# Who reads the MLP's transposed input rows out of PSUM: from VectorE to ScalarE, at the end of each output step

## The chip, the cores and the metric

The kernel is one program on 1 core of a Trainium2 chip. The metric is the time of one execution on the device, in microseconds (us), as the median of several runs.

## The reference, cut to what matters

The program computes one layer of an encoder on x of 2048 rows by 1024 columns, float32: two kinds of attention write their results side by side into `mix`, and then the part follows in which the change lies.

```python
x = x + g1 * jnp.einsum('bsm,md->bsd', mix, w_out[l])

h2 = rmsnorm(x, norm2_g[l]) * (1.0 + sc2) + sh2
ff = jnp.einsum('bsf,fd->bsd',
                jnp.square(jax.nn.relu(jnp.einsum('bsd,df->bsf', h2, w_ff1[l]))), w_ff2[l])
x = x + g2 * ff
return rmsnorm(x, final_g)
```

`mix` is, in four of its eight column groups of 128, also normalised for each head (`subln_g`) before it meets `w_out`.

## The kernel before, in words

The program runs one stage after the other: the input projection and index scores, attention, and `output_mlp` (line 1038). The last has three parts. The **output steps** compute `x1 = x + g1 * (mix @ w_out)` and `h2`, the input of the MLP. The two others are the MLP's first and second products (the matmuls into `m_ps` at L2053 and L2070).

The output steps go over 16 tiles of 128 rows. The stage is a pipeline written out by hand: `steps` (line 1184) runs `step(t)` for t from -2 to 17 on every engine. t = 4 to 11 are a hardware loop, two steps to a round; the others are unrolled, and from t = 12 on each engine also has some work for the MLP ahead of its step (`early`). Each engine executes its own list in order, and semaphores tie the lists together. What step t contains on each engine, in its order there:

- **TensorE** (line 1991): 8 transposes of `mix` of tile t+1 into the PSUM tile `mps` (L1998), then the 48 matmuls of tile t into `ops` (L2011), then 8 transposes of the normalised rows `xn` of tile t-1 into `hps` (L2021). Every float32 product is three matmuls, of a high and a low part.
- **ScalarE** (line 1415): the high part of the transposed `mix` of tile t+1, `mt_hi`, out of `mps` (L1422, L1424); the sum of squares of `x1` of tile t-1 (L1428) and its root (L1430); the sums of squares of four heads of `mix` of tile t+2 (L1434) and their root (L1438).
- **VectorE** (line 1600): `h2` of tile t-2 out of `hps`, 8 instructions of 128 x 128 with a scale and a shift for each partition (L1625); the low part `mt_lo` (L1632, L1635); `x1` of tile t-1 (L1643, L1644; the name `x` in the rows); the variance (L1649); the heads' maxima (L1654 to L1656); `xn` (L1659, L1662); and the rest of the head norm up to the scaled `mix` of tile t+2 (L1665 to L1676).
- **SyncE** issues the loads of `mix` and `x` and the stores of `x1` and `h2`.

`hps`, `mps` and `xn` are single buffers. TensorE writes the transposes of tile t-1 into `hps` only when `h2` of tile t-2 has been read out of it:

```python
                        pe.wait_ge(s_xn, t)
                        if there(t - 2):
                            pe.wait_ge(s_hu, t - 1)
                        for k in range(KT):
                            tr = nc.tensor.transpose(hps[:, k * P:(k + 1) * P], xn[:, k * P:(k + 1) * P], keep.ident[:])
                        tr.then_inc(s_ht, 1)
```

`s_hu` is counted up by the last instruction that reads `hps`; `s_ht` by the last transpose into it. SyncE waits on `s_hu` too, before it stores `h2`.

After the steps the MLP begins. Its first product, `product(0, 0)`, stands in TensorE's list at t = 16 between the matmuls of tile 15 and the transposes of tile 15. It needs a split of the first block of `h2` into a high part (`h_hi`, L1454, ScalarE) and a low part (`h_low`, L1691, VectorE), named `m_h` in the rows. Six more such blocks are split after the last step, with sums (`h_sums`) between them.

Of the kernel before, what the change touches and what calls it, by code (L numbers as in the profile page):

```python
# [27 lines left out]
ALU = mybir.AluOpType  # L28
ACT = mybir.ActivationFunctionType
AX = mybir.AxisListType  # L30

P = 128
SEQ = 2048
DM = 1024
KT = DM // P
# [1002 lines left out]
def output_mlp(nc, keep, scr, x, subln_g, w_out, w_ff1, w_ff2, final_g, out):  # L1038
# [13 lines left out]
    with ExitStack() as ctx:  # L1052
# [3 lines left out]
        def sem(name):  # L1056
            return ctx.enter_context(nc.semaphore(name))
# [29 lines left out]
        with ExitStack() as zero:  # L1087
            def sb0(name, shape, dt=F32):
                return zero.enter_context(nc.sbuf_tensor(name, shape, dt))
# [10 lines left out]
            h2 = sb0("h2", [P, 2, KT, P])  # L1100
# [10 lines left out]
        hps = ctx.enter_context(nc.psum_tensor("hps", [P, DM], F32))  # L1111
# [24 lines left out]
        s_ht = sem("s_h2_transposed")  # L1136
        s_hu = sem("s_h2")
        s_xo = [sem(f"s_x1_stored{n}") for n in range(2)]
        s_so = [sem(f"s_h2_stored{n}") for n in range(2)]
# [40 lines left out]
        def there(tile, least=0):  # L1180

            return not isinstance(tile, int) or least <= tile < NB
# [40 lines left out]
        with nc.Block(no_gpsimd_drain=True) as block:  # L1223
# [183 lines left out]
            def _(act):  # L1407
# [7 lines left out]
                def step(t, slot):  # L1415
                    other = 1 - slot
                    if there(t + 1):
                        act.wait_ge(s_mt, t + 2)
                        if there(t - 1):
                            act.wait_ge(s_o, t)  # L1420

                        nc.scalar.activation(mt_hi[:, other, 0:4], mps[:, 0:512].rearrange("p (k t) -> p k t", k=4),  # L1422
                                             ACT.Copy, scale=gcol[:, 1:2])
                        nc.scalar.activation(mt_hi[:, other, 4:KT], mps[:, 512:DM].rearrange("p (k t) -> p k t", k=4),  # L1424
                                             ACT.Copy).then_inc(s_mh, 1)
                    if there(t - 1):
                        act.wait_ge(s_x1, t)
                        nc.scalar.activation(ojunk[:], x1[:, other], ACT.Square, accum_out=oss[:, 0:1]).then_inc(s_ss, 1)  # L1428
                        act.wait_ge(s_var, t)
                        nc.scalar.activation(oss[:, 2:3], oss[:, 1:2], ACT.Sqrt).then_inc(s_std, 1)  # L1430
                    if there(t + 2):
                        act.wait_ge(s_hs, t + 3)
                        for h in range(4):
                            q = nc.scalar.activation(ojunk[:, h * P:(h + 1) * P], mix[:, slot, h * P:(h + 1) * P],  # L1434
                                                     ACT.Square, scale=st[:, 1, h:h + 1], accum_out=st[:, 4, h:h + 1])
                        q.then_inc(s_sq, 1)
                        act.wait_ge(s_q, t + 3)
                        nc.scalar.activation(st[:, 6:8, :], st[:, 4:6, :], ACT.Sqrt).then_inc(s_r, 1)  # L1438


                def h_hi(half, j):
# [62 lines left out]
                def early(t):  # L1504
# [7 lines left out]
                    if t == NB:  # L1512
                        h_hi(0, P_A11)

                steps(act, step, weights, early)
                h_hi(0, P_S1)
                h_hi(0, P_S2)
# [72 lines left out]
            def _(dve):  # L1590
# [12 lines left out]
                def step(t, slot):  # L1603
# [12 lines left out]
                        ins.then_inc(s_vx, 1)  # L1616
                        dve.wait_ge(s_vx, (t - 1) * X1_OPS + n[1])

                    if there(t - 2):

                        dve.wait_ge(s_ht, t - 1)
                        if there(t - 2, 2):
                            dve.wait_ge(s_so[slot], (t - 2 - slot) * 8)
                        for k in range(KT):
                            last = nc.vector.tensor_scalar(h2[:, slot, k, :], hps[:, k * P:(k + 1) * P],  # L1625
                                                           keep.cols[:, 2, k:k + 1], keep.cols[:, 3, k:k + 1],
                                                           ALU.mult, ALU.add)
                        last.then_inc(s_hu, 1)
                    if there(t + 1):

                        dve.wait_ge(s_mh, t + 2)
# [143 lines left out]
                def early(t):  # L1775
# [6 lines left out]
                    if t == 15:  # L1782
                        w1_low(0, 3)
                        w1_sum3(0)
                        sum_s1(0)

                steps(dve, step, weights, early)
                h_low(0, P_S1)
                sum_s3(0)
# [1031 lines left out]
```

## Time and profile before

| | |
|---|---|
| median of 3 runs | 3734.43 us (3731.29 to 3735.11) |
| the profiled execution's own time | 3733.07 us |
| its span in the profile | 3731.0 us |
| TensorE matmul busy | 3262.2 us, 87% |
| VectorE busy | 2533.6 us, 68% |
| ScalarE busy | 1840.9 us, 49% |
| output steps, first transpose of tile 0 into `hps` to the last of tile 15 | 2248.6 to 2441.8 us |

The span is the time from the first to the last recorded work, and the profiled execution's own time is 2.07 us longer. An engine's busy share is an average over all stages. In the stage of the change the rows are read in order of time instead: a row gives its start, its duration, the engine, the line and what it writes from what. In square brackets stands how long the engine sat idle before it and what ended that. A row with x8 merges 8 instructions in a row.

### The profile page before, as it was taken

The page shows a single profiled execution, that of the slowest core. Times are in us where ns is not written, and L with a number is a line of the kernel's source. Part 1 is how long each engine was busy: PE and PEld are TensorE (multiplying, and loading weights), DVE is VectorE, ACT ScalarE, POOL GpSimd, SP SyncE. Part 2 cuts the span into 40 slices and gives each one's busy share as a digit, 9 for nine tenths or more (in the row PEclk, how much of TensorE's full clock was granted, in tenths as well). Part 3 has the DMA queues.
Part 4 walks back from the last instruction along what each step waited for, and adds up shares of the span by engine and source line. Part 5 has one row for each costly group of instructions (what it writes and reads, how often), then busy time and mean ns, then how long its engine had stood idle before and what let it go on. Part 6 is the DMA issues. An engine that isn't in the chain of part 4 may idle for free. (4 is left out here: it accounts for less than half of the span.)

```text
span 3731.0 us, 45018 instructions
## 1 busy us (share of the span) xinstructions
PE 3262.2 (87%) x15808; PEld 2619.8 (70%) x15808; DVE 2533.6 (68%) x4792; ACT 1840.9 (49%) x3059; POOL 370.9 (10%) x587
## 2 busy tenths in 40 slices
PE   3797888899796799878889979979989999999999
PEld 2676666777684577756667758858868887888877
DVE  5542588877792567776766537778888775565676
ACT  2310577777772688778876653332232222322233
POOL 0010011110100100000000000001211110000131
PEclk7898989899896799989889989989999999999999
DMA  6354333322334432111101024645454445664565
GB/s 204 101 195 140 103 99 96 96 88 76 97 99 152 142 105 76 42 50 32 45 28 36 24 89 158 214 151 166 153 172 146 150 150 206 231 225 152 193 212 209
DMA packets 334617, 475.95 MB, mean 128 GB/s; under 512 B 29056, under 2 KB 218704, under 8 KB 333984
## 3 DMA queue, kind: packets, MB, share of 16 engines
q1 hardware_dynamic: 285936, 308.29, 26.3%
q0 software_dynamic: 48464, 164.88, 12.4%
q8 instruction: 123, 2.02, 0.2%
q14 instruction: 94, 0.77, 0.1%
HBM read 316.07 MB, written 156.98 MB: 127 GB/s over the span
## 5 line engine op out<-in xcount | busy, mean ns | idle before, releaser
L2053 PE MATMUL m_ps<-m_h,w_hi 128*128 128x512 f32 x1792 | 563.0, 396 | 40.6 <-DVE m_h L1691 21.0
L2053 PEld LDWEIGHTS m_ps<-m_h,w_hi 128*128 128x128 f32 x1792 | 342.0, 191 | 115.9 <-DVE m_h L1691 30.3
L904 DVE SCALAR_TENSOR_TENSOR rank<-spare,iw,rank 128x1024 f32<-128x1024 f32 (+5 forms) x330 | 332.1, 1021 | 71.9 <-ACT spare L833 66.2
L2070 PE MATMUL m_ps<-w_hi,a_hi 128*128 128x512 f32 x896 | 350.8, 391 | 12.0 <-DVE w_lo L1899 8.9
L2053 PE MATMUL m_ps<-m_h,w_lo 128*128 128x512 f32 x896 | 353.9, 395 | 0.0
L2070 PE MATMUL m_ps<-w_lo,a_hi 128*128 128x512 f32 x896 | 350.2, 391 | 0.0
L2070 PE MATMUL m_ps<-w_hi,a_lo 128*128 128x512 f32 x896 | 350.2, 391 | 0.0
L833 ACT ACTIVATE spare<-isps 128x1024 f32<-128x1024 f32 (+5 forms) x352 | 280.5, 813 | 116.8 <-PE isps L801 83.2
L801 PE MATMUL isps<-ki,iq_hi 128*128 128x512 f32 (+3 forms) x608 | 239.9, 395 | 92.2 <-ACT spare L833 68.1
L2613 ACT ACTIVATE pt<-tps 128x512 f32<-128x512 f32 (+1 forms) x432 | 233.5, 573 | 110.9 <-PE tps L2552 54.9
L2552 PE MATMUL tps<-ident,probs 128*128 128x128 f32 x1632 | 238.0, 286 | 43.0 <-DVE probs L2768 26.2
L2552 PEld LDWEIGHTS tps<-ident,probs 128*128 128x128 f32 x1632 | 189.7, 146 | 94.9 <-DVE probs L2768 34.4
L2601 ACT ACTIVATE probs<-probs,stat 128x128 f32<-128x128 f32 (+15 forms) x192 | 231.3, 1205 | 45.9 <-DVE stat L2758 45.6
L2749 DVE CUSTOM_DVE_ANT_0 probs<-sps,bias 128x1024 f32<-128x1024 f32 (+7 forms) x176 | 165.8, 962 | 126.9 <-PE tps L2552 72.3
L840 ACT ACTIVATE below<-rank,tk 128x640 int8<-128x640 f32 (+9 forms) x210 | 228.9, 1091 | 39.0 <-DVE tk L933 35.9
L1490 ACT ACTIVATE a_hi<-a_lo 128x2048 fp32r<-128x2048 f32 x56 | 107.4, 1917 | 283.4 <-DMA a_lo<-dram_aop 283.4
L801 PE MATMUL isps<-ki,iq_lo 128*128 128x512 f32 (+3 forms) x608 | 229.7, 386 | 0.0
L819 PE MATMUL r_ps<-ht_hi,r_w_hi 128*128 128x512 f32 x544 | 220.5, 405 | 7.4 <-DVE r_ev_lo L964 4.4
L1896 DVE TENSOR_TENSOR a_lo<-a_lo,a_hi 128x2048 fp32r<-128x2048 f32 x56 | 140.6, 2511 | 121.8 <-ACT a_hi L1490 121.7
L801 PEld LDWEIGHTS isps<-ki,iq_hi 128*128 128x128 f32 x608 | 121.2, 199 | 142.9 <-ACT spare L833 52.6
L819 PE MATMUL r_ps<-ht_lo,r_w_hi 128*128 128x512 f32 x544 | 217.5, 400 | 0.0
L819 PE MATMUL r_ps<-ht_hi,r_w_lo 128*128 128x512 f32 x544 | 216.1, 397 | 0.0
(281 smaller groups left out, 7055.8 us busy)
## 6 DMA issues: line engine op xcount, KB each, us to landing
w_raw<-in_w_ff SPq DMA_DIRECT2D x136, 512.0 KB, 5.5
dram_aop<-a_out POOLq DMA_DIRECT2D x224, 256.0 KB, 2.6
a_lo<-dram_aop SPq DMA_DIRECT2D x56, 1024.0 KB, 5.4
ada_w<-in_w_ada POOLq DMA_DIRECT2D x16, 1024.0 KB, 8.1
q_hi<-dram_proj_hi SPq DMA_DIRECT2D x128, 128.0 KB, 3.0
q_lo<-dram_proj_lo SPq DMA_DIRECT2D x128, 128.0 KB, 3.1
iq_hi<-dram_proj_hi SPq DMA_DIRECT2D x224, 64.0 KB, 2.4
iq_lo<-dram_proj_lo SPq DMA_DIRECT2D x224, 64.0 KB, 2.5
```

The source lines that it names most:

```text
L801: mm = nc.tensor.matmul(sps[:, job.n % 2, a:b], q[:, job.unit % IQU, job.head % 2, :], ki[:, job.c * SCH + a:job.c * SCH + b], start=part ...
L819: mm = nc.tensor.matmul(ps[:, job.n % 4, :], a[:, i % 2, job.part, :], b[:, job.g, job.part, :], start=job.part == 0 and m == 0, stop=job. ...
L833: nc.scalar.activation(spare[:, job.n % 2, 0:job.width], sps[:, job.n % 2, 0:job.width], ACT.Relu).then_inc(s_relu, 1)
L840: nc.scalar.activation(below[:, q, 0:length].bitcast(I8), ranks[job.k % 3][:, 0:length], ACT.Sign, bias=tk[:, q, TK_NT:TK_NT + 1], accum_o ...
L904: nc.vector.scalar_tensor_tensor(out=dst, in0=got, scalar=w, in1=dst, op0=ALU.mult, op1=ALU.add).then_inc(s_acc, 1)
L1896: nc.vector.tensor_tensor(s_lo[:, c % RING], s_lo[:, c % RING].bitcast(F32), s_hi[:, c % RING].bitcast(F32), ALU.subtract).then_inc(c_sl, 1)
L2053: mm = nc.tensor.matmul(ps[:, b], w[:, m % WOPS, k, :], hop[:, j, h, :, k, :], start=fresh and k == 0 and i == 0, stop=k == KH - 1 and i == 2,
L2070: mm = nc.tensor.matmul(ps[:, t], a[:, c % RING, k, t * P:(t + 1) * P], w[:, c % RING, k, :], start=first and i == 0, stop=last and i == 2 ...
L2552: tr = nc.tensor.transpose(tps[:, job.turn % TR, (2 * kk + hh) * P:(2 * kk + hh + 1) * P], probs[:, g.heads[hh] % 4, (job.first + kk) * P: ...
L2601: nc.scalar.activation(row, row, ACT.Exp, bias=stat[:, job.hm % 8, 2:3], scale=slope, accum_out=stat[:, job.hm % 8, 3:4]).then_inc(s_exp, 1)
L2613: nc.scalar.activation(pt[:, job.slot % PT, 0:width], tps[:, job.of.turn % TR, 0:width], ACT.Copy).then_inc(s_te, 1)
L2749: nc.vector.tensor_tensor_reduce(out=row[:, job.c * SCH:job.c * SCH + job.width], in0=sps[:, job.score.n % 2, 0:job.width], in1=add, scale ...
```

## The change

The 8 instructions that read `hps` leave VectorE, where they were the first work of a step, and are issued on ScalarE as activations `Identity` with the same scale and shift, as the last work of the step. The waits move with them, and so does the count on `s_hu`.

```diff
@@ ScalarE, step(t, slot)
                         q.then_inc(s_sq, 1)
                         act.wait_ge(s_q, t + 3)
                         nc.scalar.activation(st[:, 6:8, :], st[:, 4:6, :], ACT.Sqrt).then_inc(s_r, 1)
+                    if there(t - 2):
+                        act.wait_ge(s_ht, t - 1)
+                        if there(t - 2, 2):
+                            act.wait_ge(s_so[slot], (t - 2 - slot) * 8)
+                        for k in range(KT):
+                            last = nc.scalar.activation(h2[:, slot, k, :], hps[:, k * P:(k + 1) * P], ACT.Identity,
+                                                        scale=keep.cols[:, 2, k:k + 1], bias=keep.cols[:, 3, k:k + 1])
+                        last.then_inc(s_hu, 1)
@@ VectorE, step(t, slot)
-                    if there(t - 2):
-
-                        dve.wait_ge(s_ht, t - 1)
-                        if there(t - 2, 2):
-                            dve.wait_ge(s_so[slot], (t - 2 - slot) * 8)
-                        for k in range(KT):
-                            last = nc.vector.tensor_scalar(h2[:, slot, k, :], hps[:, k * P:(k + 1) * P],
-                                                           keep.cols[:, 2, k:k + 1], keep.cols[:, 3, k:k + 1],
-                                                           ALU.mult, ALU.add)
-                        last.then_inc(s_hu, 1)
                     if there(t + 1):
 
                         dve.wait_ge(s_mh, t + 2)
```

The lists of the engines show where the work comes to stand. ScalarE's list of step t = 12 before (x is `x1`, h is `h2`, `hps` holds the transposes):

```order
L1422 ACTIVATE mt_hi<-mps,gcol 128x512 [waits s_out_products,s_mix_transposed]
L1424 ACTIVATE mt_hi<-mps 128x512
L1428 ACTIVATE junk,ss<-x 128x1024 [waits s_x1]
L1430 ACTIVATE ss<-ss 128x1 [waits s_x1_variance]
L1434 ACTIVATE junk,st<-mix,st 128x128 [waits s_head_scale]
L1434 ACTIVATE junk,st<-mix,st 128x128 x3
L1438 ACTIVATE st<-st 128x8 [waits s_quotient]
L1466 ACTIVATE w_hi<-w_raw 128x512 [waits s_w1_in0]
```

The same stretch of ScalarE's list after the change:

```order
L1422 ACTIVATE mt_hi<-mps,gcol 128x512 [waits s_out_products,s_mix_transposed]
L1424 ACTIVATE mt_hi<-mps 128x512
L1428 ACTIVATE junk,ss<-x 128x1024 [waits s_x1]
L1430 ACTIVATE ss<-ss 128x1 [waits s_x1_variance]
L1434 ACTIVATE junk,st<-mix,st 128x128 [waits s_head_scale]
L1434 ACTIVATE junk,st<-mix,st 128x128 x3
L1438 ACTIVATE st<-st 128x8 [waits s_quotient]
L1444 ACTIVATE h<-hps,cols 128x128 [waits s_h2_stored0,s_h2_transposed]
L1444 ACTIVATE h<-hps,cols 128x128 x7
L1474 ACTIVATE w_hi<-w_raw 128x512 [waits s_w1_in0]
```

The eight reads of `hps` come behind the root of the heads (L1438) and ahead of the next step. No table load is added.

ScalarE's list around the end of the steps (t = 16 and 17) before; m_h are the parts of the MLP's input:

```order
L1454 ACTIVATE m_h<-m_h 128x2048 [waits s_h_in0,s_out_products]
L1428 ACTIVATE junk,ss<-x 128x1024 [waits s_x1]
L1430 ACTIVATE ss<-ss 128x1 [waits s_x1_variance]
L1454 ACTIVATE m_h<-h_sums 128x2048 [waits s_h_sums,s_out_products] x2
L1454 ACTIVATE m_h<-m_h 128x2048 [waits s_h_in2,s_out_products]
```

And after the change:

```order
L1462 ACTIVATE m_h<-m_h 128x2048 [waits s_h_in0,s_out_products]
L1428 ACTIVATE junk,ss<-x 128x1024 [waits s_x1]
L1430 ACTIVATE ss<-ss 128x1 [waits s_x1_variance]
L1444 ACTIVATE h<-hps,cols 128x128 [waits s_h2_stored0,s_h2_transposed]
L1444 ACTIVATE h<-hps,cols 128x128 x7
L1444 ACTIVATE h<-hps,cols 128x128 [waits s_h2_stored1,s_h2_transposed]
L1444 ACTIVATE h<-hps,cols 128x128 x7
L1462 ACTIVATE m_h<-h_sums 128x2048 [waits s_h_sums,s_out_products] x2
L1462 ACTIVATE m_h<-m_h 128x2048 [waits s_h_in2,s_out_products]
```

The reads of tiles 14 and 15 now stand ahead of the second split (`m_h<-h_sums`). TensorE's and SyncE's lists keep their order.

## Rows read from the trace of the kernel before

**Rows 1.** The page's part 1: engine, busy us, share of the span, instructions
```profile
PE 3262.2 (87%) x15808; PEld 2619.8 (70%) x15808; DVE 2533.6 (68%) x4792; ACT 1840.9 (49%) x3059; POOL 370.9 (10%) x587
```

**Rows 2.** Windows: stretch, length, busy (instructions) of PE, PEld, DVE, ACT, POOL, PEclk, DMA, GB/s
```profile
2248.65:2400.86 152.21, 152.21 (x769) 128.45 (x768) 118.73 (x310) 52.89 (x167) 0.00 (x0) 1.00 0.56 184
```

**Rows 3.** Timeline, PE, L2021 and L1998 from t = 1 to 16: start, us, row
```profile
2248.65 1.03 PE L2021 MATMUL hps<-ident,xn 128*128 128x128 f32 x8
2261.30 1.03 PE L2021 MATMUL hps<-ident,xn 128*128 128x128 f32 x8
...
2400.86 1.03 PE L2021 MATMUL hps<-ident,xn 128*128 128x128 f32 x8
2403.11 1.09 PE L1998 MATMUL mps<-ident,mix 128*128 128x128 f32 x8 [1.21 <-DVE mix L1676]
...
2414.97 1.03 PE L2021 MATMUL hps<-ident,xn 128*128 128x128 f32 x8
2426.74 1.03 PE L2021 MATMUL hps<-ident,xn 128*128 128x128 f32 x8
2435.10 1.22 PE L2053 MATMUL m_ps<-m_h,w_hi 128*128 128x512 f32 x2 [7.33 <-DVE m_h L1691]
...
2440.39 1.34 PE L2021 MATMUL hps<-ident,xn 128*128 128x128 f32 x8
```

**Rows 4.** Timeline, ScalarE and VectorE, step t = 1 and the start of t = 2
```profile
2237.93 0.69 ACT L1422 ACTIVATE mt_hi<-mps,gcol 128x512 fp32r<-128x512 f32 x1 [2.92 <-PE mps L1998]
2239.14 0.75 DVE L1632 SCALAR_TENSOR_TENSOR mt_lo<-mps,gcol,mt_hi 128x512 fp32r<-128x512 f32 x1 [2.72 <-ACT mt_hi L1424]
2242.91 1.06 ACT L1428 ACTIVATE junk<-x 128x1024 f32<-128x1024 f32 x1 [3.81 <-DVE x L1644]
2245.29 0.41 ACT L1434 ACTIVATE junk<-mix,st 128x128 f32<-128x128 f32 x1 [0.81 <-DVE st L1656]
2245.70 0.39 ACT L1434 ACTIVATE junk<-mix,st 128x128 f32<-128x128 f32 x1
2247.26 0.21 ACT L1438 ACTIVATE st<-st 128x8 f32<-128x8 f32 x1 [0.30 <-DVE st L1668]
2249.72 2.65 DVE L1625 TENSOR_SCALAR h<-hps,cols 128x128 f32<-128x128 f32 x8 [0.86 <-PE hps L2021]
2250.59 0.69 ACT L1422 ACTIVATE mt_hi<-mps,gcol 128x512 fp32r<-128x512 f32 x1 [3.13 <-PE mps L1998]
```

**Rows 5.** Groups of ScalarE by form (busy, mean ns), and a pair from the timeline
```profile
L2626 ACT ACTIVATE mixst<-ops,rinv 128x128 f32<-128x128 f32 x64 | 19.9, 364 | 19.9 <-PE ops L2573 19.9
L1422 ACT ACTIVATE mt_hi<-mps,gcol 128x512 fp32r<-128x512 f32 x16 | 11.0, 688 | 40.1 <-PE mps L1998 40.1
L1424 ACT ACTIVATE mt_hi<-mps 128x512 fp32r<-128x512 f32 x16 | 9.4, 590 | 0.0
1215.56 0.63 ACT L2626 ACTIVATE mixst<-ops,rinv 128x128 f32<-128x128 f32 x2 [0.93 <-PE ops L2573]
```

**Rows 6.** Timeline, the end of the output steps, ScalarE and VectorE
```profile
2426.94 1.91 ACT L1454 ACTIVATE m_h<-m_h 128x2048 fp32r<-128x2048 f32 x1 [3.92 <-PE ops L2011]
2430.36 1.23 DVE L1643 TENSOR_TENSOR x<-ops,g 128x1024 f32<-128x1024 f32 x1
2432.76 2.28 DVE L1691 TENSOR_TENSOR m_h<-m_h 128x2048 fp32r<-128x2048 f32 x1
2435.26 1.90 ACT L1454 ACTIVATE m_h<-h_sums 128x2048 fp32r<-128x2048 f32 x1
2444.31 2.30 DVE L1691 TENSOR_TENSOR m_h<-h_sums,m_h 128x2048 fp32r<-128x2048 f32 x1
```

**Rows 7.** Windows (columns as in rows 2), and a timeline row: TensorE with pauses elsewhere
```profile
960.00:975.00 15.00, 12.19 (x54) 9.71 (x55) 12.13 (x22) 13.70 (x19) 2.16 (x4) 1.00 0.32 105
1303.27 2.80 PE L2573 MATMUL ops<-va,pt 128*128 128x128 f32 x16 [2.00 <-ACT pt L2613]
1303.30:1309.00 5.70, 5.16 (x22) 3.87 (x22) 3.71 (x15) 2.74 (x8) 0.54 (x1) 0.70 0.45 132
```

## The prediction

> **What bounds the kernel now.** I read the page's busy shares first. TensorE is the busiest engine, VectorE comes second and ScalarE is busy for half of the span [rows 1], which taken alone would speak for moving work from VectorE to ScalarE. The share of a whole span says nothing of one stage, so I took the window of the steps t = 2 to 13: TensorE is busy for all of its 152.21 us, VectorE for 118.73 and ScalarE for 52.89, with the full clock granted [rows 2]. There is no wait of TensorE to take away. The timeline of TensorE gives the pace: from the transposes into `hps` of t = 1 to those of t = 13 there are 12 steps in 152.21 us, **12.68 us each** [rows 3]. VectorE's 2.65 us for `h2` start right after TensorE's transposes [rows 4] and lie beside TensorE's work.
>
> What matters is which waits come close to TensorE's pace, for TensorE must not write `hps` again before `h2` has been read out of it. Before, that read was over 2.65 us into the step and the next write came some 10 us later. After the change the read is ScalarE's last work of the step, and the next write is TensorE's last work of the same step.
>
> **The new loop of waits.** I add up the chain that now closes on itself, from rows of t = 1, where no read of `hps` stands in VectorE's way:
> - From the start of the transposes into `hps`, through those into `mps`, to `mt_hi`: 2248.65 to 2250.59, 1.94 us [rows 3, 4].
> - `mt_hi` to `mt_lo`: 2237.93 to 2239.14, 1.21 us.
> - `mt_lo`, `x1`, to its squares on ScalarE: to 2242.91, 3.77 us.
> - The squares, variance and heads' maxima, to the heads' squares: to 2245.29, 2.38 us.
> - The heads' squares, to their root: to 2247.26, 1.97 us.
> - From the root's start to the next activation: 0.11 us, its 0.21 less the overlap of 0.10 below.
> - The eight new activations: E.
> - Signal to TensorE: 0.04 us.
>
> All [rows 4]; together 11.42 us + E.
>
> **The price E.** No row has an activation with both a scale and a shift read per partition. An activation of 128 x 128 with one such operand takes 364 ns, and a pair of them 0.63 us, so they start 0.266 us apart and overlap by 98 ns. What one such operand costs is seen at 128 x 512: 688 ns with, 590 ns without, 98 ns [rows 5]. A second one makes 0.46 us, started 0.36 us apart: E = 7 x 0.36 + 0.46 = **2.98 us**. Lower bound, the second operand free: 7 x 0.266 + 0.364 = 2.23 us. Upper bound, the spacing of the heads' squares, which also read out a sum, 0.41 us [rows 4]: 7 x 0.41 + 0.40 = 3.27 us. I take 2.98, because the price of an operand is a direct difference of two rows.
>
> The Trainium skill, "ScalarE: Activation LUTs" (What ACT_TABLE_LOAD costs), has about 93 ns for each per-partition pointer operand on top of 186 ns plus 0.833 ns an element. By an estimate from it E would be 7 x 0.386 + 0.479 = 3.18 us and the sum below 2.6 us more.
>
> **A step then takes 11.42 + 2.98 = 14.40 us instead of 12.68.** TensorE's own work fits in with 1.72 us to spare, in which it waits ahead of L2021. The break-even is E = 1.26 us, 0.16 us for each activation; even the lower bound is far above it. VectorE's saved 2.65 us gain nothing in the loop: `mt_lo` waits for `mt_hi`, which needs the transposes that TensorE issues late.
>
> **The sum, in order of time.**
> - t = 2: the chain starts at `mt_hi` at 2250.59, as before. 1.21 + 3.77 + 2.38 + 1.97 + 0.11 + 2.98 + 0.04 = 12.46 us later, at 2263.05, TensorE transposes; before at 2261.30 [rows 3]. +1.8 us.
> - t = 3 to 13: 11 steps of 14.40 reach 2421.45, where before it was 2400.86 [rows 3]. **+20.6 us** in all.
> - t = 14 has no heads on ScalarE, so its read of `hps` is over before TensorE has ended the matmuls. Also TensorE waited 1.21 us for `mix` here, with VectorE late [rows 3]; with 2.65 us less on VectorE, and TensorE late itself, that wait is gone: -1.2, leaving +19.4.
> - t = 15: no wait on the new reads, for the same reason. The matmuls of tile 15 end 19.4 later (2426.74 before), about 2446.1.
> - t = 16: before, VectorE read `hps` first and began `x1` of tile 15 at 2430.36, though the matmuls were done by 2426.94 [rows 6]. Now it starts at 2446.1. `x1` and `h_low` take 4.74 until the first product starts (2430.36 to 2435.10), so that starts near 2450.9: +15.8 [rows 3, 6]. This is the one place where a relief of VectorE is felt, 3.6 us.
> - t = 17: the last transposes keep that offset (2440.39 to 2456.2). The read of tile 15 follows on ScalarE when their 1.34 are over and takes 2.9, and only then comes the split that ScalarE before had done at 2435.26 [rows 6]; it takes 1.9. VectorE's next `h_low` starts near 2462.3, before at 2444.31: **+18.0 us**. The splits behind it are one chain between ScalarE and VectorE, and TensorE waits for it, so the offset goes on into the MLP.
>
> After this no order and no instruction differs. The sum is 3733.07 + 18.0 = 3751.1 us against the profiled execution; that lies 1.4 below the median of the runs shown, and I forecast **3752 us**, 0.5% slower. E enters 13 times, 12 steps and the tail: the lower bound takes 13 x 0.75 = 9.8 off (3741.3), the upper adds 13 x 0.29 = 3.8 (3754.9).
>
> **Edits at nothing.** The wait of ScalarE on `s_ht` holds nothing up, for those transposes are a step old. The stores of `h2` are issued by SyncE later in a step, behind `s_hu`; the next item in its queue waits for TensorE's transposes, which wait for `s_hu` too, and the store is used much later. The early splits of MLP weights stand behind the read on ScalarE and go on while TensorE does 1.94 us of transposes. No table load is added, and POOL's queue has nothing in this stage.
>
> **Rivals.**
> - *The clock falls in the new pauses.* TensorE would stand for 1.7 us in 14.4. Against it: a stretch of 15 us with 2.8 us of pauses has the full clock [rows 7]. For it: after another pause, of 2.00 us, 0.70 was granted [rows 7], and after the 7.33 us wait 8 transposes take 1.34 us in place of 1.03 [rows 3]. The lower level of 1.2 GHz would nearly double the 1.94 us of transposes on the chain, +1.8 us a step, while the 1.7 us to spare cover a few slower matmuls: 12 x 1.8 = 22, about 3773 us.
> - *The relief wins, no new wait.* The place is ahead of L2021. If the new read were over when the matmuls end, only t = 14 (-1.2) and t = 16 (-3.6) would act, less 2.2 for the split that ScalarE now does late: 3733.07 - 2.6 = 3730.5 us. It decides at E = 1.26 us or a chain 1.7 us shorter. For it stand only the busy shares [rows 1]; against it each row of the chain. The Trainium skill, "TensorEngine Tiling (Array Packing)" (PSUM Bottleneck), advises to use both ScalarE and VectorE to empty PSUM; by that rule the move would come out here.
> - *The second operand is free*: 3741.3 us, the lower end, part of my forecast.
>
> **How the numbers follow.** Forecast with its bounds, 3741 to 3756: 0.80. Clock: 0.12. Relief wins: 0.05. Left for what I don't see: 0.03. The range of 8 in 10 starts at 3741 and goes up to 3763, to take in a clock that falls in some of the steps. About 0.2% (7.5 us) is what a measurement of this kernel can tell from no change. Slower by more: 0.90; the lower end of the forecast and the second rival make within 0.2% 0.08; faster 0.02.
>
> **What would show it.** Right: TensorE idle ahead of L2021 by 1.7 us in 12 steps, ended by ScalarE's `h`; steps of 14.4 us at clock 1.00; an activation of 0.46 us; VectorE's `m_h<-h_sums` 18 us later. Wrong: no wait at L2021; a clock below 1.00 between t = 2 and 13; reads 0.27 us apart; or a difference that arises outside the output steps.

## The result, and the profile after

The changed kernel takes 3750.15 us (median of 5 runs, 3746.97 to 3755.62) beside 3731.44 us of the kernel before (median of 5): +18.7 us, a ratio of 1.0052 with a 95% interval of 1.0039 to 1.0064. In a second comparison (e7 below) it was +19.4 us, 1.0053 (1.0040 to 1.0066). The forecast was 3752 us. That it lies within 2 us of the result is in part luck: it was made from a median of 3734.43 us of the kernel before, of which five runs gave 3731.44, and that error of 3.0 us is partly offset by a forecast difference that was 1.1 us too small.

Its profiled execution has a span of 3753.9 us, 22.9 over the one of before. Not all of that is the change: 2.6 us lie ahead of the first transposes into `hps` (2251.21 us in this span, 2248.65 in the other), and executions of one kernel differ by 8 us and more. So I measure from there on inside the stage, where the two traces are comparable.

The window over the steps t = 2 to 13, which answers to [rows 2] (columns as there):

```profile
2251.21:2425.12 173.91, 154.15 (x769) 127.58 (x768) 89.72 (x220) 87.05 (x266) 0.00 (x0) 1.00 0.47 163
```

The 12 steps take 173.91 us, 14.49 each in place of 12.68. TensorE, busy for the whole stretch before, now stands for 19.8 us of it. The clock is 1.00 all through. VectorE's busy time fell by 29.0 us and ScalarE's rose by 34.2: the work did move as written.

Who waited for whom from the second step to the start of the MLP (us in total, times, longest), the waits that concern the step:

```profile
DVE mt_lo L1630 <- ACT mt_hi L1424: 54.2, 13, 4.9
ACT mt_hi L1422 <- PE mps L1996: 27.3, 13, 3.1
...
PE hps L2019 <- ACT h L1444: 19.8, 12, 1.7
PE m_ps L2051 <- DVE m_h L1689: 19.7, 2, 15.8
```

The wait of TensorE for ScalarE's `h` is new and occurs 12 times. It is all of TensorE's idle time in the window above. The steps grew by 21.7 us and not by 19.8, because matmuls overlap in the rows (0.39 us each, started 0.23 apart): the last one of a step still counts as busy for 0.16 us after the next could have started, so 0.16 us of each pause doesn't show as idle. VectorE now waits 54.2 us for `mt_hi`: what it was relieved of turned into idle time.

TensorE's timeline, which answers to [rows 3] (lines of the changed kernel: L2019 is L2021 of before, L1996 is L1998, L2051 is L2053, and so on):

```profile
2251.21 1.03 PE L2019 MATMUL hps<-ident,xn 128*128 128x128 f32 x8
2265.60 1.06 PE L2019 MATMUL hps<-ident,xn 128*128 128x128 f32 x8 [1.59 <-ACT h L1444]
2280.03 1.06 PE L2019 MATMUL hps<-ident,xn 128*128 128x128 f32 x8 [1.58 <-ACT h L1444]
...
2425.12 1.06 PE L2019 MATMUL hps<-ident,xn 128*128 128x128 f32 x8 [1.58 <-ACT h L1444]
2437.82 1.03 PE L2019 MATMUL hps<-ident,xn 128*128 128x128 f32 x8
2449.59 1.03 PE L2019 MATMUL hps<-ident,xn 128*128 128x128 f32 x8
2454.53 1.22 PE L2051 MATMUL m_ps<-m_h,w_hi 128*128 128x512 f32 x2 [3.91 <-DVE m_h L1689]
2459.82 1.27 PE L2019 MATMUL hps<-ident,xn 128*128 128x128 f32 x8
2476.93 1.22 PE L2051 MATMUL m_ps<-m_h,w_hi 128*128 128x512 f32 x2 [15.84 <-DVE m_h L1689]
```

And the loop itself, ScalarE's and VectorE's rows of step t = 3, which answer to [rows 4] (TensorE's transposes of 2265.60 above come first):

```profile
2267.58 0.69 ACT L1422 ACTIVATE mt_hi<-mps,gcol 128x512 fp32r<-128x512 f32 x1 [2.12 <-PE mps L1996]
2268.79 0.75 DVE L1630 SCALAR_TENSOR_TENSOR mt_lo<-mps,gcol,mt_hi 128x512 fp32r<-128x512 f32 x1 [4.71 <-ACT mt_hi L1424]
2272.56 1.06 ACT L1428 ACTIVATE junk<-x 128x1024 f32<-128x1024 f32 x1 [3.81 <-DVE x L1642]
2274.94 0.40 ACT L1434 ACTIVATE junk<-mix,st 128x128 f32<-128x128 f32 x1 [0.81 <-DVE st L1654]
2276.89 0.21 ACT L1438 ACTIVATE st<-st 128x8 f32<-128x8 f32 x1 [0.30 <-DVE st L1666]
2277.00 2.88 ACT L1444 ACTIVATE h<-hps,cols 128x128 f32<-128x128 f32 x8
```

Read from top to bottom it is one chain: each start is set by work that began with the row above it (between the second and the third row this is VectorE's `mt_lo` and `x1`, between the third and the fourth its variance and maxima), and 0.15 us after the end of the last row (2279.88) TensorE's next transposes start at 2280.03. That closes the loop in 14.43 us.

### The profile page after: what moved, and what is told of

Same layout as the page of the kernel before. It is cut to its first block and busy times, and to the rows that moved or that the text cites. A ratio compares the mean times of both kernels' runs of the same rounds, so it can differ in the third digit from the quotient of the medians.

```text
span 3753.9 us, 45018 instructions
## 1 busy us (share of the span) xinstructions
PE 3262.1 (87%) x15808; PEld 2618.6 (70%) x15808; DVE 2492.0 (66%) x4664; ACT 1883.9 (50%) x3187; POOL 369.3 (10%) x587
## 5 line engine op out<-in xcount | busy, mean ns | idle before, releaser
L2051 PE MATMUL m_ps<-m_h,w_hi 128*128 128x512 f32 x1792 | 561.7, 395 | 42.9 <-DVE m_h L1689 19.7
L2051 PEld LDWEIGHTS m_ps<-m_h,w_hi 128*128 128x128 f32 x1792 | 341.5, 191 | 117.3 <-DVE m_h L1689 31.1
L2051 PE MATMUL m_ps<-m_h,w_lo 128*128 128x512 f32 x896 | 353.1, 394 | 0.0
```

The lines of the kernel that those rows point to most:

```text
L2051: mm = nc.tensor.matmul(ps[:, b], w[:, m % WOPS, k, :], hop[:, j, h, :, k, :], start=fresh and k == 0 and i == 0, stop=k == KH - 1 and i == 2,
```

## The experiments

All are compared with the kernel before on their own chip. Beside the difference of the medians I give the length of the stage in the one profiled execution: from the first transposes into `hps` to the start of the MLP's second product into `m_ps`. It is 206.75 us before (2248.65 to 2455.40) and 225.72 in the change (2251.21 to 2476.93), **+18.97**. It is free of what executions differ by elsewhere, but rests on one execution each; the change gave 225.72 and, in e7, 226.05 us. One part inside it varies with the clock: the first product, from its start to the transposes of tile 15, takes 4.18 to 5.29 us in these traces, though all of them issue the same matmuls there. So about 1 us of a stage's difference need not come from where the reads stand.

**e7, the change once more.** 

> The change itself on the chip of the two others: 18.7 us over the kernel before by the first comparison (14 to 24).

Measured: +19.4 us (3750.23 against 3730.82), ratio 1.0053 (1.0040 to 1.0066). The effect holds.

**e2, place or engine.** From the kernel before, VectorE's eight reads go from the head of its step to the end:

```diff
-                    if there(t - 2):
-
-                        dve.wait_ge(s_ht, t - 1)
...
                         assert n[0] == HEAD_OPS, n
+                    if there(t - 2):
+
+                        dve.wait_ge(s_ht, t - 1)
...
```

> The reads stay on VectorE, with nothing on ScalarE, but as VectorE's last work of the step, behind mix. Theory (place): they start 1.5 us behind the root where ScalarE's start 0.1 behind it, so a step takes about 15.5 us, 2.8 over 12.68, times 12, less 4.8 of relief at the end: about 29 us over the kernel before, slower than the change. Rival (ScalarE is the dear engine for it): no change against the kernel before.

Measured: +49.5 us, 1.0127 (1.0111 to 1.0143); stage +46.3. ScalarE does nothing more than before and the kernel is slower than the change. So the late place is enough to cause the wait without ScalarE. But +29 was expected, and most of the rest goes with the clock. TensorE's transposes into `hps`:

```profile
2252.77 1.03 PE L2021 MATMUL hps<-ident,xn 128*128 128x128 f32 x8
...
2268.35 1.94 PE L2021 MATMUL hps<-ident,xn 128*128 128x128 f32 x8 [2.78 <-DVE h L1675]
...
2285.40 1.94 PE L2021 MATMUL hps<-ident,xn 128*128 128x128 f32 x8 [2.75 <-DVE h L1675]
```

And windows from the start of one step's transposes on:

```profile
2268.35:2271.80 3.45, 3.45 (x17) 3.41 (x18) 0.00 (x0) 0.03 (x1) 0.00 (x0) 0.57 0.37 152
2271.80:2275.00 3.20, 3.20 (x15) 2.63 (x14) 2.02 (x3) 1.14 (x2) 0.00 (x0) 1.00 0.46 164
```

The first step, which begins with transposes at full speed, takes 15.58 us (2252.77 to 2268.35), as the loop alone gave; the later ones take 17.05. After each of the 12 pauses, of 2.75 to 2.86 us, TensorE's transposes into `hps` run at about half speed (1.94 us for 8 in place of 1.03), and those into `mps` behind them take 1.59 to 1.66 us in place of 1.04. Both are on the chain, and together they make the 1.5 us by which a step is longer. The granted clock over the first 3.45 us is 0.57, a mix of the two levels of 1.2 and 2.4 GHz; the matmuls behind are at 1.00 again.

**e1, the same reads in ScalarE's idle time.** From the change, the block moves up behind `mt_hi`, where ScalarE idled 3.8 us before `x1` came:

```diff
                                              ACT.Copy).then_inc(s_mh, 1)
+                    if there(t - 2):
+                        act.wait_ge(s_ht, t - 1)
...
                     if there(t - 1):
                         act.wait_ge(s_x1, t)
```

> The eight reads of hps stay on ScalarE, but stand right behind mt_hi, where ScalarE idles 3.8 us before x1 comes. Theory (loop of waits, set by the place): the reads of 2.9 us fit in that idle, TensorE never waits for them, steps of 12.68 us; only the relief at t = 14 (-1.2) and t = 16 (-3.6) acts, less 2.2 for the split behind the last read: about 2.6 us below the kernel before, and 21 below the change. Rival (the reads cost more on ScalarE wherever they stand): as slow as the change, 19 us over the kernel before. Rival (clock falls): not told apart here, both give no pauses.

Measured: -4.75 us, 0.9986 (0.9977 to 0.9994); stage 202.46 us, -4.3. A window of TensorE over the steps t = 2 to 13 (its end is rounded up; the transposes of t = 13 start at 2398.04, 151.76 us after the first, 12.65 a step) and ScalarE's rows of t = 2:

```profile
2246.28:2398.40 152.12, 152.12 (x773) 128.89 (x772) 89.80 (x221) 87.84 (x267) 0.00 (x0) 1.00 0.58 190
```
```profile
2248.82 0.59 ACT L1424 ACTIVATE mt_hi<-mps 128x512 fp32r<-128x512 f32 x1
2249.29 2.91 ACT L1431 ACTIVATE h<-hps,cols 128x128 f32<-128x128 f32 x8
2253.21 1.06 ACT L1436 ACTIVATE junk<-x 128x1024 f32<-128x1024 f32 x1 [1.01 <-DVE x L1642]
```

The same eight activations, nearly as long (2.91 us against 2.88), cost nothing here: TensorE is busy for the whole window, and ScalarE still waits 1.01 us for `x1`. With e2 this settles the rival of the engine: ScalarE's reads cost nothing in the early place, and VectorE's cost more than the change in the late one. The stage gained 1.7 us more than I expected. 1.0 of it is the first product, which takes 4.29 us to the next transposes where it took 5.29, at a granted clock of 0.64 over it against 0.50; 0.45 lies in the 12 steps and 0.26 at t = 14. Why the clock comes back sooner there is not shown: the change has the same pause ahead of this product (3.91 us, here 3.90) and took 5.29 us, and 5.28 in e7.

**e3, the reads first.** As e1, with the block ahead of `mt_hi`.

> The reads on ScalarE as the first work of the step, where VectorE had them. Theory: TensorE's write of hps does not wait for them, but mt_hi starts 1.95 us later, and the way over mt_lo, x1 and the heads to mix is then 26.6 us for two steps, 13.3 a step: +7.6, less 2.6 in the tail, so about 5 us over the kernel before (2 to 9), with TensorE waiting ahead of the transposes into mps and not ahead of those into hps. Rival (cost of the engine): 19 us over.

Measured: +8.2 us, 1.0021 (1.0012 to 1.0030); stage +5.9. The waits of TensorE:

```profile
PE mps L1996 <- DVE mix L1674: 7.4, 6, 1.3
```

As expected TensorE waits ahead of the transposes into `mps`, in every other step (6 times), and never ahead of those into `hps`. So the early place is not free by itself: there is a second loop of the stage, over `mt_hi` and `mix`, with 13.4 us a step (2248.78 to 2409.49 for 12).

**e4, half of the reads each.** `s_hu` is counted twice a step (SyncE's wait on it is doubled in the same way as TensorE's):

```diff
@@ ScalarE, last of the step
-                        for k in range(KT):
+                        for k in range(KH, KT):
@@ VectorE, first of the step
+                        for k in range(KH):
@@ TensorE
-                            pe.wait_ge(s_hu, t - 1)
+                            pe.wait_ge(s_hu, 2 * (t - 1))
```

> Four of the eight reads back on VectorE as its first work, four on ScalarE as its last. Theory: E falls from 2.98 to 3 x 0.36 + 0.46 = 1.54 us, 0.28 over the break-even of 1.26, so a step takes 12.96 us and 12 of them add 3.4; with the relief at the end about 1 us over the kernel before (-1 to +4). Rival (cost grows with the work moved, no threshold): half of the change's, 9 us over.

Measured: +0.75 us, 1.0002 (0.9994 to 1.0011), which can't be told from no change; stage +1.5. TensorE waits 12 times for ScalarE's reads:

```profile
PE hps L2029 <- ACT h L1444: 2.3, 12, 0.2
```

The 12 steps take 156.70 us (2248.45 to 2405.15), 13.06 each: 4.5 us more than before, where the change had 21.7. Half of the work left at the late place costs a fifth, and not half. That is the threshold: only what goes beyond the slack is paid for. The slack is smaller than the 1.26 us forecast. In the change a step without its reads is 14.43 - 2.88 = 11.55 us, which leaves 12.68 - 11.55 = 1.13 us. ScalarE's four reads take 1.49 us here, 0.36 beyond it, and 12 x 0.36 = 4.3.

**e5, shorter reads.** The shift `sh2` is left out of the reads:

```diff
                             last = nc.scalar.activation(h2[:, slot, k, :], hps[:, k * P:(k + 1) * P], ACT.Identity,
-                                                        scale=keep.cols[:, 2, k:k + 1], bias=keep.cols[:, 3, k:k + 1])
+                                                        scale=keep.cols[:, 2, k:k + 1])
```

> The change with the shift sh2 left out of h2 (the result lacks it), so that each read has one per-partition operand. Theory: 364 ns each, 0.266 apart, E = 2.23 us, 0.65 to 0.75 less; 13 times that is 8.5 to 9.8 us less than the change: about 9 us over the kernel before, steps of 13.7 to 13.8 us. Rival (the wait is a fixed cost of the hand-over, not of the reads' length): as the change, 19 us over.

Measured: +7.2 us, 1.0023 (1.0013 to 1.0032); stage +8.6. The eight reads take 2.17 us instead of 2.88 (`2259.81 2.17 ACT L1444`), 0.71 less, and a step 13.78 on average (2248.43 to 2413.81 for 12). The 12 steps are 8.5 us shorter than the change's, which is 12 x 0.71, and the read behind them gives 0.7 more. The stage is 10.3 us shorter; the other 1.1 us are matmuls and transposes at t = 16 that ran faster, by the clock (the first product 4.44 us against 5.29, the transposes behind it 1.03 against 1.27).

**e8 and e9, longer reads.** Two and four more reads of `hps` a step, into a junk tile, at t = 2 to 13 (the diff is that of e8; in e9 a 4 stands for the 2):

```diff
+                        for k in range(2 if not isinstance(t, int) or t < 14 else 0):
+                            nc.scalar.activation(ojunk[:, (4 + k) * P:(5 + k) * P], hps[:, k * P:(k + 1) * P], ACT.Identity,
+                                                 scale=keep.cols[:, 2, k:k + 1], bias=keep.cols[:, 3, k:k + 1])
```

> The change with two more reads of hps per step up to t = 13, into a junk tile. Theory of the loop: each adds its spacing of 0.345 us, so steps of 15.2 us, a pause of TensorE of 2.3 to 2.4, and 8.3 more than the change, about 28 over the kernel before, if the granted clock stays. Theory of the clock: in e2 pauses of 2.75 were followed by transposes at half the clock (1.94 us for 8); if that begins at 2.3 already, steps of 16.7 us and about 46 over.

> Four more reads per step up to t = 13. Theory of the loop alone: steps of 15.85 us, 16.6 more than the change, 36 over the kernel before. With the clock as in e2 (pauses of 3.0 us on ScalarE's account in place of 2.75 on VectorE's): 1.5 to 1.8 more a step, steps of 17.4 to 17.6, about 55 over. It tells whether e2's extra cost hangs on the pause or on VectorE.

Measured: e8 +36.7 us, 1.0095 (1.0081 to 1.0109), stage +37.5; e9 +46.3 us, 1.0119 (1.0104 to 1.0135), stage +48.2. Both lie between the two figures of their expectations. First e8, then e9:

```profile
2282.31 1.07 PE L2022 MATMUL hps<-ident,xn 128*128 128x128 f32 x8 [2.27 <-ACT h L1447]
2297.56 1.94 PE L2022 MATMUL hps<-ident,xn 128*128 128x128 f32 x8 [2.40 <-ACT h L1447]
...
2364.20 1.07 PE L2022 MATMUL hps<-ident,xn 128*128 128x128 f32 x8 [1.83 <-ACT h L1447]
```
```profile
2300.69 1.94 PE L2022 MATMUL hps<-ident,xn 128*128 128x128 f32 x8 [3.10 <-ACT h L1447]
2318.30 1.07 PE L2022 MATMUL hps<-ident,xn 128*128 128x128 f32 x8 [1.90 <-ACT h L1447]
2334.25 1.94 PE L2022 MATMUL hps<-ident,xn 128*128 128x128 f32 x8 [3.10 <-ACT h L1447]
```

In e8 the first two pauses, of 2.30 and 2.27 us, are followed by transposes at full speed (1.06 and 1.07 us for 8). The six others of 2.31 to 2.40 us are followed by slow ones, of 1.65 to 1.94 us, and two of 2.16 and 2.06 us by 1.30 and 1.15; after 1.83 and 1.54 they take 1.07. In e9, 9 of the 12 groups of transposes take 1.94 us, after pauses of 2.95 to 3.10; the three others take 1.07, after 1.80 to 1.92. So e2's extra cost goes with TensorE's pause and not with VectorE: here ScalarE makes it. What about the pauses decides, these runs don't separate.

**e6 and e10, the tail.** e6 is e1, with the read of tile 15 taken out of the step and put behind ScalarE's first split of `h_sums`. e10 is the kernel before, with VectorE's read of tile 15 behind `sum_s2`:

```diff
@@ e6, ScalarE
                 h_hi(0, P_S1)
+                last_read(LAST, LAST % 2)
@@ e10, VectorE
                 sum_s2(0)
+                dve.wait_ge(s_ht, NB)
...
                 h_low(0, P_S2)
```

> As e1, and the read of tile 15 stands behind ScalarE's first split of h_sums instead of ahead of it. Theory: VectorE's next h_low no longer waits for the transposes and the read of tile 15; it starts about 9 us earlier than in the kernel before, and the MLP with it: about 9 us below the kernel before (-11 to -6). Rival (the splits' chain is held by the loads of h2 or by TensorE): as e1, 2.6 below.

> The kernel before with one edit: VectorE reads tile 15 out of hps not ahead of its first h_low of the sums, but behind sum_s2, where it idles 2.0 us. Theory: that h_low follows xn and the split of ScalarE at 2437.2 in place of 2444.31; the chain up to h_low of S2 ends 6.7 earlier: about 7 below the kernel before. If e6's 13.8 came from the order of the tail alone, this one would reach it too; by the theory 4 to 5 us of it need the reads on ScalarE.

Measured: e6 **-13.8 us**, 0.9972 (0.9961 to 0.9982), stage -11.3; e10 -10.2 us, 0.9973 (0.9962 to 0.9983), stage -6.9. By the stage the two differ by 4.4 us, as the theory has it, but that is one trace each. The ratios, which stand for -10.4 and -10.1 us, don't separate them, and e6's median of -13.8 lies near the end of its interval. So that e6 needs the reads on ScalarE for part of its gain rests on the traces alone. The medians also lie 2.5 and 3.3 us below what the stages show, which no row here explains. At the second product TensorE waits 8.85 us in e6 and 8.34 in e10, where it waited 13.67 before and 15.84 in the change. VectorE's tail in e6, where the `h_low` in the second row had waited 10.09 us for ScalarE in the change:

```profile
2427.84 0.75 DVE L1669 TENSOR_SCALAR xn<-x,ss 128x1024 f32<-128x1024 f32 x1
2429.44 2.29 DVE L1698 TENSOR_TENSOR m_h<-h_sums,m_h 128x2048 fp32r<-128x2048 f32 x1 [0.85 <-ACT m_h L1462]
2431.65 2.28 DVE L1707 TENSOR_TENSOR h_sums<-m_h,h_sums 128x2048 f32<-128x2048 f32 x1
```

The `h_low` of the sums starts 184.38 us after the first transposes into `hps` (2245.06 to 2429.44), before 195.66 (2248.65 to 2444.31). These 11.3 us are 2.3 more than the 9 expected. Behind the transposes of tile 14 it starts 9.4 us earlier (8.20 us after them against 17.57), and 1.9 are gained before: the wait at t = 14 that is gone here too, and 0.45 in the steps. e6 is faster than both kernels.

## Why the prediction was right

- **That a new wait ahead of L2021 would set the pace: right.** 12 waits, ended by `h`; e1 removes them with the reads still on ScalarE, and e2 brings them back without ScalarE. So the place causes them.
- **Where the read stood before: loosely put.** The prediction has it over 2.65 us into the step and the next write some 10 us later. By [rows 3, 4] it ends at 2252.37, 3.72 us after the transposes start, and the next write comes 8.93 us later. Nothing in the sum rests on it.
- **The chain's other terms: right.** 1.94, 1.21, 3.77, 2.38, 1.97 and 0.11 us were summed; the rows above give 1.98, 1.21, 3.77, 2.38, 1.95 and 0.11.
- **E = 2.98: 0.10 too much.** One read takes 0.464 us as worked out (0.46), but they start 0.345 us apart and not 0.36, so the eight take 2.88. The Trainium skill's figure ("ScalarE: Activation LUTs", What ACT_TABLE_LOAD costs) gave 3.18 as an estimate; the measured 2.88 is nearer to the value from the rows.
- **The hand-over to TensorE, 0.04 forecast: 0.14 to 0.15 measured.** The 0.04 was the step from TensorE's last transpose to VectorE's start (2249.68 to 2249.72), the other direction. By luck this mis-sized term and E cancel, and the four steps outside the hardware loop came out at 14.39 to 14.43 against 14.40. The eight inside it take 14.50 to 14.55, which no term foresaw: in one of them `mt_hi` starts 2.06 us after the transposes in place of 1.98, in another the reads start 0.16 behind the root in place of 0.11. Together 173.91 - 152.21 = +21.7 over the 12 steps against +20.6.
- **The break-even of 1.26 us: 0.13 too high.** With the hand-over as measured it is 1.13, and e4 bears it out.
- **t = 14: -1.4** (12.70 against 14.11) for -1.2. **t = 15:** 11.77 both times, no wait, right.
- **t = 16: -3.4** (from the transposes of tile 14 to the first product 4.94 against 8.36 us) for -3.6, the one relief by VectorE.
- **t = 17: +2.1** (first product to second 22.40 against 20.30) for +2.2: the split behind the last read. In e6 the read stands behind the split, and this stretch takes 14.34 us (2426.18 to 2440.52). VectorE's `m_h<-h_sums` starts 214.65 us into the stage in the change (2251.21 to 2465.86) against 195.66: 19.0 us later for 18 forecast.
- **Sum:** 21.7 - 1.4 - 3.4 + 2.1 = +18.97 in the stage (unrounded), +18.0 forecast, +18.7 and +19.4 by medians.
- **The rival of the clock:** it did not happen in the change, with pauses of 1.58 to 1.70 us and 1.00 granted throughout. It is a real one all the same: with pauses of 2.1 to 2.4 us it is there in eight steps of ten (e8), and at 2.75 in every step (e2). I had priced it at +1.8 us a step; in e2 it was 1.5 (17.05 against 15.58).
- **The rival "the relief wins":** false for the change, true for e1, where the reads fit in an idle of ScalarE. The Trainium skill's advice to use both engines ("TensorEngine Tiling (Array Packing)", PSUM Bottleneck) is followed by the change and by e1 alike, and one is slower by 0.5% and the other faster by 0.1%: here the place decides.
- **The second operand is free:** false, 0.464 us a read against 0.382 (the median in e5).

## What to carry to other kernels

Before work is moved to a less busy engine, look for who waits on its end, and add up the whole way from that waiter's last work back to itself. A single buffer (`hps`) that is written last in a step and read last in the same step closes a loop of the pipeline. Read early it doesn't close that loop, but it may delay what stands behind it: as ScalarE's first work the same reads cost 8.2 us (e3). Look for an idle stretch of the receiving engine that is long enough (here 3.8 us for 2.9), and at the last rounds see what now stands behind the moved work.

## What the runs showed of the hardware that I had not expected

- With TensorE busy before and after, pauses of 1.6 to 1.7 us left it at 1.00 in 12 of 12 steps (the change), 2.75 to 2.86 us were followed by transposes at about half speed in 12 of 12 (e2). In between (e8, 2.06 to 2.40) it was the one or the other.
- A stretch at the lower clock can shorten the next pause. In e9 each fourth group of transposes runs at full speed. In the step ahead of it the lower clock reached into the matmuls, so these ended later and the pause was 1.80 to 1.92 us in place of about 3. Windows of e9 from 3.3 to 3.4 us after the start of the transposes: of a step in which the low stretch was over by then, and of the one ahead of the pause of 1.90:

```profile
2269.60:2273.00 3.40, 3.40 (x16) 2.81 (x15) 2.22 (x3) 1.14 (x2) 0.00 (x0) 1.00 0.42 154
2304.00:2307.50 3.50, 3.50 (x12) 2.80 (x11) 1.84 (x3) 1.17 (x2) 0.00 (x0) 0.62 0.46 150
```

- Eight activations with two per-partition operands start 0.345 us apart while each takes 0.464, an overlap of 0.12 us and not the 0.10 of the pair with one operand. The number of operands doesn't explain it: eight with one (e5) take 0.382 each and 2.17 in all, so they start 0.255 apart and overlap by 0.13.
